# Stick-breaking attention between the input projection's products, output projection tile by tile between the differential attention's steps

## What was changed

It reorders the column groups of the projection (the one with stick-breaking's q and k comes third instead of last), and places the four heads of stick-breaking attention between the tiles of the last three groups: of each six tiles of products, scores after the first, suffix sums after the fourth, values after the sixth. The projection's products rotate over five PSUM banks instead of eight; stick-breaking has the other three. The output projection runs per token tile, both column groups, in the differential steps that follow the tile's norm; the turn of a token tile goes through one bank in two halves. All four remainders of the output projection's weights are made by GpSimd (two before), and its weights keep buffers of their own for the high parts. Buffers move: the turned q and k lie in ring buffer 0, stick-breaking's work in ring buffer 2, small things in ring buffer 3, and the slots of the pieces follow. The differential scores are scaled when q and k are copied, and their maximum is negated by the reduction. The cross norms of tiles 0 and 1 move between the last output products.

```diff
-ORDER = (4, 5, 0, 1, 2, 3)
+ORDER = (4, 5, 3, 0, 1, 2)
...
-STEPS = T * H + 4
+A_STEPS = T * H + 3
+STEPS = T * H + 13
+B_BANK = (6, 7, 3)
+W_BANK = (0, 1, 2, 4, 5)
+A_BANK = (2, 0, 1)
...
     # GpSimd
-                    if n >= 2:
-                        q = 10 + n
-                        p, half, w = split_piece(l, q)
...
+                out_low(12)
+                pool.wait_ge(*g_out(l, 3))
+                pool.wait_ge(*a_tr(l, 8))
...
+                for q in (13, 14, 15):
+                    out_low(q)
...
     # ScalarE
+                for u in range(24):
+                    s, r = 3 + u // 8, u % 8
+                    if r == 0:
+                        split_high(l, 2 * s + 1)
...
+                    if r == 4:
+                        split_high(l, 2 * s + 2)
...
+                    if u % 6 == 0:
+                        b_breaks(u // 6)
+                    if u % 6 == 3:
+                        b_weights(u // 6)
...
     # VectorE
-                            step(nc.vector.reduce_max(stat(MAXA + 2 * i + m), bank[(2 * i + m) % 3][:, 0:n], AX.X))
-                            done(dve, scale_(stat(MAXA + 2 * i + m), stat(MAXA + 2 * i + m), -0.125), a_max)
+                            done(dve, nc.vector.reduce_max(stat(MAXA + 2 * i + m), bank[A_BANK[(2 * i + m) % 3]][:, 0:n], AX.X, negate=True),
+                                 a_max)
...
     # TensorE, the input projection
+                            if s >= 3:
+                                u = 8 * (s - 3) + 4 * half + t
...
+                                if u % 6 == 0:
+                                    b_scores(u // 6)
+                                if u % 6 == 3:
+                                    b_suffix(u // 6)
+                                if u % 6 == 5:
+                                    b_values(u // 6)
...
     # TensorE, after it
-                for i in range(STEPS):
-                    a_step(i)
-                    b_step(i)
...
-                for c in range(C):
-                    for t in range(T):
-                        ins = nc.tensor.transpose(bank[c][:, t * P:(t + 1) * P], xn[:, t, c::C], ident[:, :])
-                    ins.then_inc(mix_tp.sem, 1)
...
+                for i in range(STEPS - 2):
+                    if i < A_STEPS:
+                        a_step(i)
+                    for t in range(T):
+                        r = i - 4 * t - 10
+                        if 1 <= r <= 4:
+                            out_part(t, (r - 1) % 2, (r - 1) // 2)
+                    for t in range(T):
+                        r = i - 4 * t - 10
+                        if r in (0, 1):
+                            mix_turn(t, r)
+                    if i in (24, 25):
+                        cross_norm(i - 24)
```

More of the change, by code:

```diff
@@ L195, in trunk @@
         bv = cut(work, 8192, T, 256)
-        rot = cut(work, 4096, 4, 128)
-        sq_c = cut(work, 4608, 1024)
+        bo = cut(ring[3], 0, T, 256)
+        rot = cut(ring[3], 1024, 4, 128)
+        sq_c = cut(ring[3], 1536, 1024)
+        bo_sq = cut(ring[3], 2560, T, 256)
         cuv = cut(work, 9216, T, 512)
@@ L202, in trunk @@
         mn = cut(work, 4096, MT, D)
-        pa0 = [cut(work, 9216, 512), cut(work, 10240, 512), rt[:, 0:512]]
-        pa1 = [cut(work, 9728, 512), cut(work, 10752, 512)]
+        pa0 = [cut(work, 512 * n, 512) for n in range(3)]
+        pa1 = [cut(work, 512 * n, 512) for n in (3, 4)]
+        pT = cut(work, 2560, 2, 512)
+        sq = cut(work, 3584, 512)
         h_flat = hT[:, :, :].rearrange("p c s -> p (c s)")
[L208 to L211, removed]
+        sp_buf = ring[2][:, 0:1280]
+        w_buf = ring[2][:, 1280:2560]
+        mixT_r = [split_r[:, C * S + a:C * S + a + 2 * C * P].rearrange("p (w c s) -> p w c s", w=2, c=C) for a in (4096, 9216)]
         cqT = cut(work, 0, 2, S)
@@ L372, in wait_split_free @@
         def wait_split_free(eng, l, q):
-            if q % 2 == 0 and q >= 2:
+            if q >= 14:
+                eng.wait_ge(*proj(l, 24))
+            elif q >= 12:
+                eng.wait_ge(*half_used(l, 6))
+            elif q % 2 == 0 and q >= 2:
                 eng.wait_ge(*half_used(l, q // 2))
-            elif q == 15:
-                eng.wait_ge(*o_mm(l, 4))
             elif q >= 3:
@@ L388, in _ @@
                 released[m:m + 2] = [kv(l, 2), kv(l, 4)]
-                released[f:f + 10] = [w_lo(l, 2 * n + 1) for n in range(8)] + [cq(l, 4), co_mm(l, 8)]
+                released[f:f + 10] = [w_lo(l, 2 * n + 1) for n in range(6)] + [o_mm(l, 8), o_mm(l, 8), cq(l, 4), co_mm(l, 8)]
                 released[x_:x_ + 2] = [e_used(l, nth(0, 0, 1)), e_used(l, nth(0, 0, 3))]
@@ L395, in load @@
             def load(p, dst, src, wait=True):
-                if TURN[p] and wait:
+                if TURN[p] and wait and not second_half(p):
                     sp.wait_ge(*released[max(q for q in range(p) if slot(q) == slot(p))])
@@ L549, in _ @@
-                pool.wait_ge(*g_out(l, 6))
-                yb = xn[:, :, 512:768]
[L551 to L555, removed]
+                    masked(ring[2][:, 1280:2816], b_wm)
@@ new lines, in _ @@
+                b4, yb = (v.rearrange("p t (g d) -> p t g d", g=G) for v in (bo, xn[:, :, 512:768]))
+                done(pool, nc.gpsimd.tensor_tensor(yb, b4, stat(240, 16).rearrange("p (t g) -> p t g", t=T)[:, :, :, None]
+                                                   .broadcast_to([P, T, G, 64]), ALU.mult), b_wm)
+                a, n = ROWS["b_out"]
+                yb = xn[:, :, 512:768]
+                done(pool, nc.gpsimd.tensor_tensor(yb, yb, rows[:, None, a:a + n].broadcast_to([P, T, n]), ALU.mult), pool_step)
@@ L556, in _ @@
+                a, n = ROWS["c_out"]
+                done(pool, nc.gpsimd.tensor_tensor(xn[:, :, 768:1024], cuv[:, :, 0:256], rows[:, None, a:a + n].broadcast_to([P, T, n]),
+                                                   ALU.mult), b_wm)
+                for q in (13, 14, 15):
+                    out_low(q)
                 pool.wait_ge(*g_out(l, 7))
@@ L741, in _, with b_breaks @@
[L741 to L744, removed]
+                    act.wait_ge(*proj(l, 8 + t + 1))
+                    done(act, nc.scalar.activation(bT[:, t, :], bank[W_BANK[(8 + t) % 5]][:, :], ACT.Copy,
+                                                   scale=0.125 if t < 2 else 1.0), proj_act)
+                def b_breaks(h):
+                    for j, (a, n) in enumerate(B_JOB):
+                        act.wait_ge(*b_min(l, 3 * h + j + 1))
+                        step(nc.scalar.activation(sp_buf[:, a:a + n], sp_buf[:, a:a + n], ACT.Exp))
+                        done(act, nc.scalar.activation(sp_buf[:, a:a + n], sp_buf[:, a:a + n], ACT.Ln, bias=1.0), b_ln)
@@ new lines, in b_weights @@
+                def b_weights(h):
+                    for j, (a, n) in enumerate(B_JOB):
+                        act.wait_ge(*b_sfx(l, 3 * h + j + 1))
+                        if h and j == 0:
+                            act.wait_ge(*b_pv(l, h))
+                        done(act, nc.scalar.activation(w_buf[:, a:a + n], bank[B_BANK[j]][:, 0:n], ACT.Exp), b_w)
+                for u in range(24):
+                    s, r = 3 + u // 8, u % 8
+                    if r == 0:
+                        split_high(l, 2 * s + 1)
+                    if u == 1:
+                        group_seed(l, 1, 16, 64)
+                    if r == 4:
+                        split_high(l, 2 * s + 2)
+                    if u == 21:
+                        split_high(l, 13)
+                    if r >= 4 and s < 5:
+                        t = r - 4
+                        act.wait_ge(*proj(l, 4 * s + t + 1))
+                        done(act, nc.scalar.activation(xn[:, t, 512 * (s - 3):512 * (s - 2)], bank[W_BANK[(4 * s + t) % 5]][:, :], ACT.Copy),
+                             proj_act)
+                    if u % 6 == 0:
+                        b_breaks(u // 6)
+                    if u % 6 == 3:
+                        b_weights(u // 6)
@@ L746, in a_step @@
+                for n in range(0, 8, 2):
+                    cc, b = TURNED[n]
+                    act.wait_ge(*a_tr(l, n + 1))
+                    done(act, nc.scalar.activation(aT[:, cc, :], bank[b][:, :], ACT.Copy, scale=0.125), aT_act)
                 def a_step(i):
@@ L765, in a_norm @@
                 def a_norm(i):
-                    if i >= 7 and (i - 7) % H == 0 and (i - 7) // H < T - 1:
+                    if i == 0:
+                        act.wait_ge(*b_out(l, H))
+                        done(act, nc.scalar.activation(bo_sq, bo, ACT.Square), g_sq)
+                    if i == 2:
+                        group_seed(l, 2, 16, 64)
+                        split_high(l, 14)
+                    if i == 4:
+                        split_high(l, 15)
+                    if i >= 7 and (i - 7) % H == 0 and (i - 7) // H < T:
@@ L784, in b_step @@
[L784 to L795, removed]
```

(159 more changed lines are left out.)

317 lines of the change are left out of this document (108 added, 209 removed).

## The program it belongs to

```python
h = rmsnorm(x, norm_mix[l])
proj = h @ w_in[l]                      # 1024 -> 2816
aq, ak, av, bq, bk, bv, cu, cv = split(proj)
# A: differential attention, 4 heads, two causal softmax maps of dim 64 each, value dim 128
ya = diff_attention(rotary(aq), rotary(ak), av, lam, subln_a[l], lam_init)    # RMSNorm per head
# B: stick-breaking attention, 4 heads of dim 64, strictly causal
#    z = q k / 8; log_keep = log_sigmoid(-z); after = sum of log_keep over the later keys
#    w = exp(log_sigmoid(z) + after); out = w v
yb = rmsnorm(stick_breaking(bq, bk, bv), norm_b_out[l])
# C: u * (W_s v + b) with a causal 128 x 128 W_s in each chunk, 4 groups of 64
yc = rmsnorm(chunk_spatial_gating(gelu(cu), gelu(cv), ...), norm_c_out[l])
x = x + concat(ya, yb, yc) @ w_out[l]   # 1024 -> 1024
x = x + memory_cross_attention(rmsnorm(x, norm_cross[l]), ...)
x = x + hierarchical_moe(rmsnorm(x, norm_ffn[l]), ...)
```

## Where the time went without the edit

| what | before |
|---|---|
| median of three runs | 1497.36 us (1496.31 to 1497.56) |
| the profiled execution | 1497.06 us, span 1495.4 us |
| TensorE busy | 1301.5 us (87%) |
| VectorE busy | 987.5 us (66%) |
| ScalarE busy | 791.5 us (53%) |
| GpSimd busy | 142.7 us (10%) |

### Its profile

One profiled execution on the slowest core, in us unless ns is written; L12 is line 12 of the kernel. 1 busy time (PEld: TensorE's weight loads), 2 busy tenths in 40 slices (PEclk: granted clock), 3 DMA queues, 4 the chain that ended last, 5 costly groups with the idle time before them and its releaser, 6 DMA issues.

```text
span 1495.4 us, 17508 instructions
## 1 busy us (share of the span) xinstructions
PE 1301.5 (87%) x6228; PEld 1051.4 (70%) x6228; DVE 987.5 (66%) x1406; ACT 791.5 (53%) x1099; POOL 142.7 (10%) x137
## 2 busy tenths in 40 slices
PE   4999988699879999999759998887994899999990
PEld 3788755587657888888548885556873688888870
DVE  4545358735567888888574346684446688888865
ACT  3342346415326888878543314542352678888862
POOL 1000011300000000010040000121001110000002
PEclk9999989699979999999869998888996899999995
DMA  8432000115247999999583110000216599999925
GB/s 283 165 113 85 28 1 1 41 31 197 95 173 277 400 411 416 412 415 390 197 236 113 57 57 1 1 1 15 113 57 253 205 400 414 413 412 410 402 107 197
DMA packets 53136, 298.99 MB, mean 200 GB/s; under 512 B 8880, under 2 KB 11984, under 8 KB 39504
## 3 DMA queue, kind: packets, MB, share of 16 engines
q1 hardware_dynamic: 32192, 243.28, 41.6%
q0 software_dynamic: 9232, 33.98, 6.3%
q10 hardware_dynamic: 11648, 20.91, 3.7%
HBM read 274.03 MB, written 24.12 MB: 199 GB/s over the span
## 4 chain that ended last, share of the span: by engine, by line
PE 77%; DVE 13%; ACT 4%; issue 3%; POOL 1%; DMA 1%; ACTq 1%; POOLq 0%; DVEq 0%
PE bank L1472 68%; PE bank L1647 3%; PE bank L1808 2%; DVE st L976 2%; DVE ring_r L976 2%; PE bank L1861 1%; DVE st L973 1%; DVE X L1457 1%; DVE hT L973 1%; PE bank L1485 1%; POOL work L515 1%; PE bank L1671 1%; DVE X L976 1%; DVE st L1177 1%; DVE hT L976 1%
## 5 line engine op out<-in xcount | busy, mean ns | idle before, releaser
L1472 PE MATMUL bank<-ring_r,split_r 128*128 128x512 f32 (+1 forms) x2112 | 593.5, 384 | 4.0 <-DVE split_r L1004 4.0
L1472 PE MATMUL bank<-split_r 128*128 128x512 f32 x1536 | 498.0, 399 | 12.8 <-DVE split_r L976 12.8
L976 DVE TENSOR_TENSOR ring_r<-ring,split_r 128x2048 fp32r<-128x2048 f32 x192 | 433.5, 2287 | 57.3 <-ACT split_r L879 57.0
L1472 PEld LDWEIGHTS bank<-ring_r,split_r 128*128 128x128 f32 x2112 | 387.4, 190 | 80.1 <-issue 3.2
L879 ACT ACTIVATE split_r<-ring 128x2048 fp32r<-128x2048 f32 x192 | 366.4, 1917 | 111.2 <-PE bank L1472 85.5
L1472 PEld LDWEIGHTS bank<-split_r 128*128 128x128 f32 x1536 | 292.5, 190 | 74.9 <-DVE split_r L976 14.4
L976 DVE TENSOR_TENSOR ring_r<-ring,ring_r 128x2048 fp32r<-128x2048 f32 (+1 forms) x28 | 59.9, 2140 | 118.9 <-ACT ring_r L683 118.7
L683 ACT ACTIVATE ring_r<-ring 128x2048 fp32r<-128x2048 f32 (+1 forms) x32 | 57.9, 1808 | 125.7 <-PE bank L1472 110.4
L573 POOL DMA_INDIRECT work<-xn_dram,lists x32 | 54.1, 1690 | 474.5 <-PE bank L1808 429.1
L976 DVE TENSOR_TENSOR split_r<-bank,split_r 128x512 fp32r<-128x512 f32 x112 | 74.6, 686 | 27.6 <-ACT split_r L884 18.6
L1472 PE MATMUL bank<-work 64*128 64x128 f32 (+3 forms) x128 | 55.7, 518 | 17.9 <-ACT work L754 12.0
(11 more groups left out here) (230 smaller groups left out, 1432.2 us busy)
## 6 DMA issues: line engine op xcount, KB each, us to landing
ring<-in_w_gate SPq DMA_DIRECT2D x32, 2048.0 KB, 10.1
ring<-in_w_up SPq DMA_DIRECT2D x32, 2048.0 KB, 9.5
ring<-in_w_down SPq DMA_DIRECT2D x32, 2048.0 KB, 10.3
ring<-in_w_in SPq DMA_DIRECT2D x10, 2048.0 KB, 9.7
y_dram<-work ACTq DMA_DIRECT2D x32, 512.0 KB, 10.3
ring<-in_w_out SPq DMA_DIRECT2D x4, 2048.0 KB, 8.7
xn_dram<-xn POOLq DMA_DIRECT2D x2, 2048.0 KB, 13.1
X<-in_x SPq DMA_DIRECT2D x4, 512.0 KB, 7.7
```

The lines of the kernel that those rows point to most:

```text
L976: return nc.vector.tensor_tensor(o, a, b, op)
L1472: return nc.tensor.matmul(o, w, v, start=first, stop=last)
```

## Measured

The kernel needs nearly the same time, 0.49% less.

The changed kernel takes 1490.07 us (median of ten runs, 1486.58 to 1494.36) against 1497.9 us before in the same comparison: ratio 0.9951, interval 0.9939 to 0.9963. It is about 8 us faster; 24 us had been forecast. The profiled execution took 1492.01 us.

What follows compares the result with a forecast made beforehand. Attention was taken as bound by the stick-breaking chain, with dense output projection after it. Per layer, of 42 us to gain, 8, 3, 18 and 4 go back: 9 saved, plus 3 from cross norms; two layers 24: 1473 us, range 1446 to 1498.

Steps and rivals of the forecast that it cites:

- TensorE's work is moved, not removed: Per layer, stick-breaking's TensorE work, some 41 us, nearer 36 at full clock, moves into and lengthens the input projection.
- Stalls in the projection: Input projection, per layer: about 5 us of stalls at the stick-breaking chain and 3 us at the earlier spatial gating.
- The first eleven differential steps: Differential attention's first eleven steps, without filler and below full clock: about 18 us a layer given back.
- The strongest way to slower: First differential steps: VectorE alone paces, held by GpSimd's four weight remainders; 20 us more per layer, about 1513 us; slower 0.12.
- The turning and the last tiles: Given back per layer: 3 us at the turning and 4 us at the last tiles.
- The two early cross norms: Two cross norms already done by the end of the output projection save about 3 us more a layer.
- The experts' stage keeps its length: The experts' stage should keep its length: no change in time there.

## Afterwards

### Why the prediction was right in its direction and wrong in its size

**Main cause.** The change makes the kernel faster because output products fill TensorE during the later differential steps. With them issued only after those steps, the kernel took 1525.6 us, 35 us more than the changed kernel and 1.75% more than the one before; TensorE's granted clock then stayed at 0.50 in those steps, where it is 0.97 with the products, and the two effects were not separated. Most of the gain is lost again because three GpSimd subtractions of 128x2048 elements, 4.5 us each and back to back, hold up VectorE just where it paces the steps: three of its operations of 0.2 to 0.4 us took 4.60, 3.30 and 4.67 us, in both layers. With the three subtractions cut to 64 columns, the term they feed left out and as many matmuls run, the kernel took 1466.8 us, 30 us below the kernel before instead of 8. With the same work on VectorE it took 1472.7 us.

That GpSimd holds VectorE is read from the timeline: VectorE's long operations end within 0.2 us of GpSimd's ends, at 236.0, 238.4, 243.0, 247.6 and 252.1 us. The Trainium skill, SBUF — State Buffer, section "Who interferes with whom", says that a VectorE instruction with two inputs in SBUF, or a tensor_scalar in a two-port mode, contends with a GpSimd instruction that reads SBUF, that the loser is blocked entirely, and that reductions never contend. The trace agrees: a tensor_tensor (3.30 us), a tensor_scalar (4.67, in a mode that the trace does not show) and a scalar_tensor_tensor with two SBUF inputs (4.60) were held, and the reductions of 128x256 from PSUM beside them took 0.44 us each.

**TensorE's work is moved, not removed: right.** TensorE has 6228 instructions before and after. About 36 us a layer were expected to move into the projection. In layer 1 the products and what lies between them took 119.6 us before (777.9 to 897.5 us) and 156.5 us after (780.7 to 937.1 us): 36.9 us more.

**Stalls in the projection: too many forecast.** 5 us for the stick-breaking chain and 3 us for the earlier spatial gating were put down for each layer. Layer 1 shows none of either: scores and suffix sums cost 2.35 and 4.33 us a head, the values 2.09 (10.49 us for 36 products and the values, less 8.40 for 36 products), and four heads make 35 of the 36.9 us. Layer 0 took 41.6 us more (116.5 to 158.2 us), so some 5 us there are beyond the work. The chain leaves TensorE at the gating, from 85.3 to 97.3 us: TensorE was idle for 1.2 us there, and in the 12.7 us behind it its granted clock was 0.73, which by an estimate from these two numbers costs 3.4 us. The traces of two other kernels, with the subtractions on VectorE and with the output products issued later, have the same 1.2 us of idle time but a clock of 1.00 behind it, and their projections took 154.9 us. So 16 us were put down for the two layers and some 5 came. Here luck helped the direction: with all 16 and the rest as measured, the time would by this estimate be about 1501 us, above the kernel before.

**The first eleven differential steps: the step that failed.** The prediction lost 18 us a layer there, for want of a filler and for a low clock, and put GpSimd's hold on VectorE at nothing in its sum. From the first step to the first output product, 221.9 to 278.9 us in layer 0, they took 57.0 us, and 54.6 us in layer 1. TensorE's work in them, estimated as busy time by granted clock (42.69 us at 0.53, 40.23 us at 0.56), is some 22.5 us, so the loss was 34 and 32 us. With the subtractions cut to 64 columns the same way took 44.1 and 44.0 us: 13 and 11 us of the loss are the hold, and the 21 us left are near the 18 of the forecast. The term that failed is the hold. Two of VectorE's operations were also held beside GpSimd's multiplications (2.08 and 2.45 us, where such operations took 0.16 and 0.28 us at 225 us); what that costs was not tested. Half clock was expected too, and came: TensorE was granted 0.55 from 222 to 253 us and 0.50 until 279 us. What it cost beside the hold is known only in part. Extra matmuls with no reader raised the clock, and the kernel took 1490.3 us, no less than without; with the subtractions cut too it took 1465.2 against 1466.8 us, and in the one layer in which the clock then stayed up (0.96) the way to the first output product fell from 44.1 to 40.4 us. How the rest of the loss divides stays open.

**The strongest way to slower, right in mechanism and too large.** The prediction named it: VectorE alone paces the first steps and is held by GpSimd's four remainders, 20 us a layer, 1513 us. It set this beside the forecast, as the way to a slower kernel (chance 0.12), where it belonged inside the sum. The row was there: a VectorE operation that took 3.2 us in the kernel before, beside a GpSimd remainder (a second one took 3.7 us, at 247.9 us), and the diff moves more of these into a stretch with less else in it. Only three of the four stand in these steps (the first is made during the projection), and they cost 12 us a layer. So the time ended 17 us above the forecast and still below the kernel before.

**The turning and the last tiles: nearly right.** 3 and 4 us a layer were put down as lost. TensorE was idle for 0.9 us around the turning of q and k (217.5 to 222 us) and for 3.1 us at the last tiles (321 to 350 us), and for 0.9 and 2.9 us in layer 1.

**The two early cross norms: right.** 3 us a layer were forecast. From the end of the output products to the end of the first query and score products it took 21.3 us before and 17.7 us after, in both layers.

**The experts' stage keeps its length: right to some 2 us.** From the projection's start to the cross-attention's first turns, layer 0 takes 0.9 us more (307.3 before, 308.2 after) and layer 1 8.3 us less (312.0, 303.7): 7.4 us together, where the medians differ by 7.8. In the profiled pair, whose spans differ by 5.0 us, the rest is 2.4 us longer; 2.3 of that lie between the store of layer 0's last expert and the first sum of the gathered rows (740.5 to 756.2 us before, 741.2 to 759.2 us after).

### What to carry to other kernels

When work is moved so that another engine paces a stretch, list everything that runs beside that engine there, and charge what its neighbour on GpSimd holds up by GpSimd's duration, not by the size of the small operation that waits. An operation of 128x1 elements that takes microseconds in one place of the trace and 0.16 us elsewhere is the sign to look for; doing the neighbour's work on the held engine itself can be cheaper. Filling a stretch that another engine paces with dense products was worth 35 us here, and TensorE's granted clock rose from 0.50 near its start; matmuls that only kept the clock up, with no work of their own, bought nothing clear of the noise.

### What the runs showed of the hardware that was not expected

- By the trace (GpSimd's spans in it are rough) VectorE got one such operation through for each GpSimd operation: at 236.04 us the multiplication was issued 0.03 us before GpSimd's next one began (236.07 us), and it still ended with that one, 2.45 us later.
- TensorE's granted clock stayed at 0.50 for the 26 us from 253 to 279 us in which the trace has it busy without a gap, with the differential steps' small matmuls. It rose to 1.00 near the start of the output projection: about 280 us, behind its first product (278.9 us), in layer 0, and about 993 us, behind its first transposes and 3 us before its first product, in layer 1. With all of this issued eight steps later it stayed at 0.50 until 300 us. A busy TensorE in the records is not a TensorE at full clock.
- The same subtraction of 128x2048 elements took 2.29 us on VectorE and 4.50 us on GpSimd. The Trainium skill's GPSIMD Engine Reference, section "Elementwise — side-by-side cycle accounting", gives 4497 and 2293 ns for a two-input addition of 2048 float32 columns; the trace agrees.
